# A second dense pass that ends at step 112, with the gates of the last tiles placed beside the sampled tile's rows

## What was changed

The second pass's blocks stand in steps 61 to 111 instead of 61 to 123. The dense addition for tiles 4 to 6 moves from step 124 to step 114. The gates of tiles 4, 5 and 6 begin at steps 115, 116 and 117 instead of 125, 126 and 127, and that of tile 0 comes last, at step 121 instead of 120; the gates of tiles 7 and 8 begin one step earlier. Buffers change with it: the last gates use the block and chunk buffers, which are free by then, instead of the ring of gathered rows, and there are four sets of gate statistics instead of three.

```diff
--- before.py
+++ after.py
@@ -156,7 +156,7 @@
 W_GROUPS = 32 * len(DENSE)
 
 W_STEPS = ((96, 0, 9), (32, 17, 29), (32, 33, 45), (32, 49, 57))
-V_STEPS = ((10, 60), (61, 124))
+V_STEPS = ((10, 60), (61, 112))
 
 
 def share(n, steps, t):
@@ -186,11 +186,11 @@
 
 
 LATE_AT = 59
-ADD_AT = {60: 0, 124: 1}
-FOLD_AT = TAIL
-GATES = (1, 2, 3, 7, 8, 0, 4, 5, 6)
-BEGIN = (63, 68, 73, 97, 113, TAIL, TAIL + 5, TAIL + 6, TAIL + 7)
-LAST = 6
+ADD_AT = {60: 0, 114: 1}
+FOLD_AT = TAIL + 1
+GATES = (1, 2, 3, 7, 8, 4, 5, 6, 0)
+BEGIN = (63, 68, 73, 96, 112, 115, 116, 117, TAIL + 1)
+LAST = 5
 END = BEGIN[-1] + 5
 
 
@@ -1812,7 +1812,7 @@
             stage = sb("weight_stage", [P, CHUNKS, PIECE, EB])
             vb = sb("v_blocks", [P, 4, D])
             wc = sb("w_chunks", [P, 2, GROUP * P, EB])
-            gst_all = sb("gate_stats", [P, 3, 8])
+            gst_all = sb("gate_stats", [P, 4, 8])
             g_ple = sb("g_ple_sb", [P, KD])
 
 
@@ -1834,7 +1834,7 @@
             after_choice = (sco2[:, :, :].rearrange("p r t -> p (r t)"), sco[:, 0, :, :].rearrange("p r t -> p (r t)"))
 
             def gst_of(n):
-                return gst_all[:, n % 3, :]
+                return gst_all[:, n % 4, :]
 
             def ple_of(n):
                 return after_choice[n % 2][:, 0:PLE]
@@ -1842,20 +1842,23 @@
             def pleT_of(n):
                 return after_choice[n % 2][:, PLE:2 * PLE].rearrange("p (k t) -> p k t", k=PB)
 
+            wc_flat = wc[:, :, :, :].rearrange("p n t r -> p (n t r)")
+
             def junk_of(n):
-                return rows[:, 0, :] if n >= LAST else cT[:, :, :].rearrange("p k t -> p (k t)")
+                return wc_flat[:, 0:D] if n >= LAST else cT[:, :, :].rearrange("p k t -> p (k t)")
 
             def en_of(n):
-                return rows[:, 1, :] if n == LAST + 1 else en
+                return {LAST + 1: vb[:, 0, :], LAST + 2: vb[:, 1, :]}.get(n, en)
 
             def enT_of(n):
-                return rows[:, 2, :].rearrange("p (k t) -> p k t", k=KD) if n == LAST + 1 else cT[:, :, :]
+                own = {LAST + 1: vb[:, 2, :], LAST + 2: vb[:, 3, :]}
+                return own[n].rearrange("p (k t) -> p k t", k=KD) if n in own else cT[:, :, :]
 
             def y_of(n):
-                return rows[:, n - LAST + 2, :] if n > LAST else hs[:, GROUP, :]
+                return c[:, n - LAST - 1, :] if n > LAST else hs[:, GROUP, :]
 
             def pp_of(n):
-                return rows[:, 5, :] if n == LAST + 1 else pp
+                return {LAST + 1: wc_flat[:, D:2 * D], LAST + 2: wc_flat[:, 2 * D:3 * D]}.get(n, pp)
 
             LATE = KD + 6
 
@@ -2172,8 +2175,8 @@
                         act.wait_ge(s["acc_done"], i - 6)
                     if n == 0:
                         act.wait_ge(s["late_in"], 16 * LATE)
-                    if n == LAST:
-                        act.wait_ge(s["acc_done"], 3)
+                    if n >= 4:
+                        act.wait_ge(s["y_ready"], n - 3)
                     gst, junk = gst_of(n), junk_of(n)
                     ac.activation(junk[0:r, :], h_of[i][0:r, :], ACT.Square, accum_out=gst[0:r, 0:1])
                     act.drain()
@@ -2196,8 +2199,8 @@
                     y, pp = y_of(n), pp_of(n)
                     if 0 < n <= LAST:
                         act.wait_ge(s["y_out"], 16 * n)
-                    if n > LAST + 1:
-                        act.wait_ge(s["sum_ready"], n - 1)
+                    if n == LAST + 3:
+                        act.wait_ge(s["sum_ready"], LAST + 1)
                     for b in range(2):
                         src = in_psum(f"gate{b}", n)
                         ac.activation(y[0:r, b * 512:(b + 1) * 512], src[0:r, :], ACT.Sigmoid).then_inc(s["sm_sb"], 1)
@@ -2329,8 +2332,8 @@
                     dve.wait_ge(s["gate_rms"], n + 1)
                     if i == 0:
                         dve.wait_ge(s["sm_sb"], JOBS["fold", 1] + 1)
-                    if n > LAST + 1:
-                        dve.wait_ge(s["sm_ps"], JOBS["enT1", n - 2] + 1)
+                    if n == LAST + 3:
+                        dve.wait_ge(s["sm_ps"], JOBS["enT1", LAST] + 1)
                     gst, en = gst_of(n), en_of(n)
                     v.reciprocal(gst[0:r, 2:3], gst[0:r, 1:2])
                     dve.drain()
```

## The computation

```python
def peer(x, wq, keys1, keys2, u_tab, v_tab):
...
        act = jax.nn.gelu(jnp.einsum('td,thkd->thk', xb, u_tab[expert]).astype(jnp.float32), approximate=False)
        return jnp.einsum('thk,thkd->td', (gate * act).astype(xb.dtype), v_tab[expert])
...
    h = h + peer(rmsnorm(h, norm_ffn), peer_wq, keys1, keys2, peer_u, peer_v)
    gate = jax.nn.sigmoid((rmsnorm(h, norm_ple) @ ple_gate).astype(jnp.float32))
    h = h + ((p_l @ ple_in).astype(jnp.float32) * gate).astype(h.dtype)
...
    y_prompt = rmsnorm(hp, norm_final)
    y_sample = rmsnorm(hs, norm_final)
```

## Where the time went without the edit

| what | before |
|---|---|
| median of three runs | 4143.58 us (4125.28 to 4144.04) |
| the profiled execution's own time | 4147.56 us |
| its span | 4145.5 us |
| PE busy | 3403.4 us (82%) |
| DVE busy | 2903.8 us (70%) |
| ACT busy | 1150.0 us (28%) |
| POOL busy | 1775.4 us (43%) |
| gathers' queue (q0) | 762.41 MB, 48.9% of the DMA engines' span |
| SyncE's and ScalarE's transfers (q1) | 421.53 MB, 28.2% |

### One profiled run, no edit

How to read it: one execution, slowest core, us unless ns; L and a number is a source line. 1 busy time by engine, 2 the same in 40 slices (tenths; PEclk the granted TensorE clock), 3 DMA queues, 4 the chain that set the end, 5 groups by cost and what they waited for, 6 DMA issues and landing times.

```text
span 4145.5 us, 45952 instructions
## 1 busy us (share of the span) xinstructions
PE 3403.4 (82%) x16154; PEld 2686.3 (65%) x16154; DVE 2903.8 (70%) x6533; ACT 1150.0 (28%) x2662; POOL 1775.4 (43%) x1503
## 2 busy tenths in 40 slices
PE   5667998888887777775659999999996998888898
PEld 3557887787776767674646776766873665555554
DVE  0422375979898789876898886986886767777742
ACT  1214242333323232316970331332420100010013
POOL 3100004333435635563246554644555655555520
PEclk8579998999998888886659999999997999999998
DMA  7742438676967987897779999999999999999970
GB/s 175 231 150 94 163 123 309 248 304 236 347 246 295 378 302 274 302 373 300 247 281 399 379 365 377 379 387 340 388 370 356 381 376 398 398 398 398 397 259 19
DMA packets 433631, 1258.26 MB, mean 304 GB/s; under 512 B 61271, under 2 KB 178551, under 8 KB 405738
## 3 DMA queue, kind: packets, MB, share of 16 engines
q0 software_dynamic: 209232, 762.41, 48.9%
q1 hardware_dynamic: 209786, 421.53, 28.2%
q10 hardware_dynamic: 14384, 71.40, 4.4%
HBM read 1194.11 MB, written 86.15 MB: 309 GB/s over the span
## 4 chain that ended last, share of the span: by engine, by line
PE 31%; DMA 16%; ACT 5%; ACTq 1%; issue 1%; DVE 0%; SPq 0%; POOL 0%; DVEq 0%; POOLq 0%
PE pbank L2035 23%; DMA v_blocks<-in_peer_v_dram 15%; PE pbank L2064 3%; ACT late_sb L2151 2%; PE pbank L2003 2%; PE pbank L2020 2%; ACT late_sb L2153 1%; ACTq L2152 1%; PE pbank L2070 1%; SPq L1926 0%; DMA expert_rows<-in_peer_u_dram,slot_data 0%; PE pbank L389 0%; DMA weight_stage<-h_after_mixer 0%; ACT cT_sb L2189 0%; DVE late_sb L2313 0%
## 5 line engine op out<-in xcount | busy, mean ns | idle before, releaser
L341 POOL DMA_INDIRECT expert_rows<-in_peer_u_dram,slot_data x1088 | 1393.9, 1281 | 1870.2 <-DVE slot_data L403 1122.8
L2035 PE MATMUL pbank<-v_blocks,w_chunks 128*128 128x512 f32 x3072 | 1413.7, 618 | 201.8 <-DMA v_blocks<-in_peer_v_dram 145.9
L403 DVE CUSTOM_DVE_ANT_0 expert_rows<-expert_rows,c_three 128x1024 f32<-128x1024 f32 x1088 | 1288.6, 1222 | 242.9 <-DMA expert_rows<-in_peer_u_dram,slot_data 231.5
L2035 PEld LDWEIGHTS pbank<-v_blocks,w_chunks 128*128 128x128 f32 x3072 | 941.9, 310 | 620.3 <-issue 262.7
L2301 DVE SCALAR_TENSOR_TENSOR late_sb<-expert_rows,slot_data,late_sb 128x1024 f32<-128x1024 f32 x320 | 411.5, 1286 | 153.1 <-DMA expert_rows<-in_peer_v_dram,slot_data 149.9
L341 POOL DMA_INDIRECT expert_rows<-in_peer_v_dram,slot_data x320 | 329.6, 1030 | 247.0 <-DVE late_sb L2301 215.4
L2020 PE MATMUL pbank<-late_sb 128*128 128x128 f32 x1536 | 274.1, 339 | 85.1 <-ACT late_sb L2153 57.0
L2020 PEld LDWEIGHTS pbank<-late_sb 128*128 128x128 f32 x1536 | 250.7, 245 | 132.0 <-issue 122.5
L2313 DVE TENSOR_SCALAR late_sb<-iota,slot_rows 128x128 f32<-128x128 f32 x768 | 218.4, 369 | 135.3 <-ACT slot_rows L2142 67.7
L2151 ACT ACTIVATE late_sb<-iota,slot_rows 128x128 f32<-128x128 f32 x768 | 243.4, 390 | 9.3 <-ACT weight_stage L2160 4.5
L971 PE MATMUL mbank<-cT_sb,w_ring 128*128 128x128 f32 x1536 | 192.2, 290 | 31.4 <-DMA w_ring<-relaid_weights 31.4
(11 more groups left out here) (406 smaller groups left out, 4189.8 us busy)
## 6 DMA issues: line engine op xcount, KB each, us to landing
w_ring<-relaid_weights SPq DMA_DIRECT2D x168, 1024.0 KB, 7.8
v_blocks<-in_peer_v_dram SPq DMA_DIRECT2D x256, 512.0 KB, 13.9
w_chunks<-spread_weights SPq DMA_DIRECT2D x64, 768.0 KB, 25.6
spread_weights<-weight_stage ACTq DMA_DIRECT2D x12, 2048.0 KB, 10.4
spread_weights<-late_sb ACTq DMA_DIRECT2D x12, 2048.0 KB, 10.2
late_sb<-relaid_weights ACTq DMA_DIRECT2D x20, 1024.0 KB, 9.1
expert_rows<-in_peer_u_dram,slot_data POOLq DMA_INDIRECT x1088, 9.4
w_ring<-in_w_in_dram SPq DMA_DIRECT2D x9, 1024.0 KB, 7.9
```

The costliest lines, as they stand in the source:

```text
L341: nc.gpsimd.indirect_dma_start(rows[:, n % RING, :], None, u_tab if kind == "u" else v_tab, bass.IndirectOffsetOnAxis(ap=idx[:, at:at + 1] ...
L403: nc.vector.tensor_tensor_reduce(out=rows[:, n % RING, :], in0=rows[:, n % RING, :], in1=c[:, i % 3, :], scale=1.0, scalar=0.0, op0=ALU.mu ...
L2035: m = t_.matmul(bank[2 * i + b][:, :], wc[:, k % 2, i * P:(i + 1) * P, r], vb[:, n % 4, b * 512:(b + 1) * 512], start=(e == 0), stop=(e == ...
```

## Forecast, written ahead of the run

The prediction took blocks and gathers to compete for full DMA engines, and summed the last block's end, five gates, waits and closing time: 4024 + 86 + 34 + 9 = 4153. It predicted 4152 us, range 4112 to 4186.

## Timing with the edit

New time over old: 1.0045, so close to no change.

The changed kernel takes 4154.09 us (median of 20 runs, 4137.30 to 4180.66), the kernel before 4139.28 us (20 runs, 4125.28 to 4151.50). The ratio is 1.0045, 95% interval 1.0032 to 1.0059: about 0.45% slower, some 15 to 19 us.

A forecast was written before the change was run, and what follows sets the result against it.

The forecast's parts named there:

- three chances: Whole kernel: faster by over 0.5% 0.22, within 0.5% 0.43, slower by over 0.5% 0.35.
- the sum: Whole kernel: last block's end 4024, five gates 86, tail waits 34, after the last product 9, giving 4153 us.
- the 19 blocks: Second dense pass: VectorE must wait for some 19 blocks more, 19 x 5.2 = 99 us without gathering.
- the rows left over: Behind the last block: forty gathered rows of 1.28 us remain.
- late rows: Rival: time is lost while VectorE waits and no rows are gathered, so the last come late; no chance given.
- The strongest way to the other side: Dense pass: blocks alone on DMA, TensorE's idle time 40 us less, pass ends near 3985, kernel 4113 us; faster 0.22.
- The share of 0.36: Old dense pass: after the gathers, DMA falls to a share of 0.36, from 1.04 while expert rows are gathered.
- The wait between the norms of tiles 4 and 5: Tail: eight gathered rows keep TensorE waiting some 14 us between the gates of tiles 4 and 5.
- The other waits: Tail: fold, norm and transposes of the sampled tile, now last, and the other transposes cost about 20 us.
- The five gates: Behind the last block: five gates stand where three stood, 5 x 17.2 = 86 us.

## Looking back

### Why the prediction was right

The forecast was 4152 us, some 7 us above the old span it started from, by a dense pass that ends earlier and a tail behind its last block that grows by more. Measured were 4154.09 us against 4139.28 us, ratio 1.0045 (1.0032 to 1.0059). The likeliest of the three chances had been no change beyond 0.5%; the ratio lies just inside, and its interval reaches over the edge. The way in which the time moves was right and so was the mechanism; that 4152 and 4154 lie 2 us apart is partly luck. That span, 4145.5 us in the profiled execution, is 6 us above the old median of 4139.28, and the sum put the rise at about half of the 15 to 19 us that were measured: it had the pass 3 us too long and the tail 12 us too short.

**The main cause.** The change moves work of TensorE behind the last block and takes none of it away, and the longer tail has new waits of TensorE in it, more than the pass saves. From the first dense addition to the end, the trace gives 1012.2 us before and 1028.6 after. The second dense pass ends 45 us sooner (932 to 888 us), of which 34 us are the gates of tiles 8 and 0, which only moved behind it. The tail behind the last block grows by 61 us (80 to 141). In it TensorE is idle 38.3 us instead of 18.5, and 25 of the 38 lie in two places. Ahead of tile 4's products 22.4 us pass (13.5 before), because VectorE adds eight gathered rows between the norms of tiles 4 and 5, and tile 4's products stand behind tile 5's transposes. Ahead of the sampled tile's, now last, 11 us pass with fold, norm and transposes in the open. In the pass TensorE is idle 11 us less, so its idle time grows by 8.4 us in all. The other 8.0 of the 16.4 us are busy time for the same 1,990 matmul records: some 2 us are products at a lower clock (below), and the rest is about the 5 us by which TensorE's busy time in the same work differs among these traces (783 to 788 us for the pass in six of them). With the norms of tiles 4 to 6 put together ahead of those rows, the kernel took 1.0018 of the old time (1.0006 to 1.0030) instead of 1.0045 (1.0032 to 1.0059), with a tail of 130 us.

**The pass.** The sum put its end at 4024 instead of 4066 us, 42 us sooner; the trace has 45. It held that VectorE would wait 99 us longer, with no rows gathered, for the 19 blocks now asked for earlier. Its waits for gate sums while rows were still to be gathered rose from 12.0 to 115.6 us, which is 104 more. They stood at the sums of tiles 2, 3 and 7; at tile 8's sum and at the dense addition, where the forecast also had them, there was none.

**What VectorE's waits cost.** The forecast counted the rows left over but put no price on their being late, without saying how firm that was. In the longest of these waits, 66 us, the DMA share fell to 0.53, so late rows were the rival. With tile 7's sum put ten steps later that wait vanished, but VectorE then waited 54 us at the dense addition; its waits came to 104.9 us instead of 115.6, and the kernel took 1.0066 of the old time (1.0039 to 1.0092): nothing was won. That run moved the waits and hardly shortened them. Against late rows speaks the tail: the sampled tile's last row is added at 4073.2 us, and the fold that needs it runs at 4095.6, right behind tile 6's products, so the rows had 22 us to spare; and the norms put together won 11 us though the last row came within 2 us of where it did, counted from the first dense addition. The slack is there only because gates stand beside the rows: with the earlier blocks alone, TensorE had no products for 47.5 us while the last rows were added.

**The strongest way to the other side** was that blocks alone on the DMA engines would save TensorE 40 us of idle time, for 4113 us. Its idle time in the pass fell only from 107 to 96 us, and its waits for blocks from 102.2 to 92.8. The old pass had such a stretch already, at its end. Windows of the kernel before (us, busy us of PE, PEld, DVE, ACT and POOL, clock, DMA share, GB/s), beside gathers and behind them:

```profile
3600.00:3700.00 100.00, 79.47 (x177) 52.38 (x177) 71.63 (x58) 5.18 (x13) 56.61 (x55) 0.90 1.04 397
4000.00:4050.00 50.00, 49.23 (x121) 26.55 (x120) 0.90 (x2) 7.70 (x19) 0.00 (x0) 1.00 0.23 72
```

TensorE is idle 20.5 of 100 us beside gathers and 0.8 of 50 us behind them. The old pass ran 69 us behind its last gathered row (from 3996.6 to 4065.6 us), which with 12 us of VectorE's waits makes 81 us without gathers. The changed pass has 116 us of waits and no such end. So the stretches in which rows are gathered beside blocks shrank from about 851 to 772 us. In the old pass TensorE was idle for about 12% of them; by an estimate from that, 79 us less are worth some 10 us, which fits the 11 measured. The share of 0.36 that the forecast read as "after the gathers" is of a window that begins before the last rows; behind them it is lower, 0.23 between 4000 and 4050 us.

**The tail was undersized.** The sum had 129 us behind the last block, the trace has 141. The wait between the norms of tiles 4 and 5 was put at 14 us; the whole stretch is 22.4. Besides the eight rows (10.9 us) it holds the wait for ScalarE, which takes tile 4's square sum only after tile 8's products, and tile 8's gate sum. The other waits (20 us in the sum) took 16.5. The five gates were put at 86 us and took 91.2, because the products behind these two stretches are slower. The sum took 13.73 us for the larger part of every gate; the old tail had one slow one as well, tile 4's with 16.15 us. Windows of the changed kernel (us, busy us of PE, PEld, DVE, ACT and POOL, clock, DMA share, GB/s) show it:

```profile
3999.00:4016.40 17.40, 17.39 (x40) 7.47 (x40) 13.95 (x14) 3.19 (x5) 10.95 (x10) 1.00 0.82 286
4016.40:4038.80 22.40, 5.26 (x20) 3.71 (x20) 17.93 (x18) 11.97 (x32) 9.96 (x9) 0.56 0.67 241
4038.80:4046.00 7.20, 7.19 (x12) 3.16 (x13) 6.74 (x6) 0.23 (x1) 5.68 (x6) 0.70 0.97 341
4046.00:4054.90 8.90, 8.90 (x22) 3.95 (x21) 8.27 (x9) 1.88 (x2) 7.02 (x6) 1.00 0.99 371
```

In tile 8's products the granted clock is 1.00, the upper of the engine's two levels (2.4 GHz). In the 22.4 us behind them, with 5.3 us of matmuls, it is 0.56, near the lower one (1.2 GHz), and it is back at 1.00 only within tile 4's products: they take 16.10 us against 13.97 for tile 8's. The sampled tile's, behind 11 us with 3.4 us of matmuls, take 16.20 us. The Trainium skill, page "TensorE: Matmul & The Clock Gate", section "What's actually happening", says that the array's clock halves when it has been idle and returns under work; this trace agrees, with 0.56 and 1.00. The price here is 2.1 to 2.2 us a time.

**What each part of the change does.** The earlier blocks alone, in the old order of gates, gave 1.0127 (1.0093 to 1.0160): the pass of 898 us was as short as the change's within 10 us, but the last rows, the sampled tile's gate and three more gates followed one after another in a tail of 170 us. The new order alone, with the blocks at their old steps, gave 1.0020 (1.0003 to 1.0037): 21 us off the pass, 31 onto the tail. Against that new order alone, the changed kernel's earlier blocks take 23 us off the pass (911 to 888) and put 30 onto the tail (111 to 141). So the earlier blocks need the gates beside the rows, and even then the tail takes more than the pass gives.

**Still open.** Putting the sampled tile's fold and norm ahead of tile 6's products gave 1.0029 (1.0014 to 1.0045); its tail is 3 us shorter, which the timing does not tell from the changed kernel. What the wait ahead of the last gate costs is thus read from the trace (11 us) and not confirmed by a run. Whether the norms together and a hidden fold would bring the old time back was not tried. No run took VectorE's waits away, so what the gathers would win from that time is open too.

### What to carry to other kernels

Where one engine's work fills a stretch, moving a stage forward on it moves the rest back: count that engine's idle time on both sides of the move, not the time at which the stage ends. Before giving other work to an engine that feeds such a tail, look at what stands between two of its short feeding operations in program order; here eight rows of 1.3 us between two norms were about half of a stretch of 22 us without products. And compare single traces from the last mark that the change does not touch: here the part ahead of it differed by up to 32 us among eight executions, while the times behind it followed the timed ratios within 8 us.

### What the runs showed of the hardware

A lower DMA share need not mean that TensorE lacks work: in a wait of VectorE of 66 us it was 0.53 and TensorE was busy for 62 of the 66 us, where beside gathers, at 1.04, it was busy for 79 of 100. Moved to another place, the wait came back as 54 us, and the time from the first dense addition differed by 4 us. And a stretch with little work for TensorE costs more than its length: behind 22.4 us with 5.3 us of matmuls (granted clock 0.56), and behind 11 us with 3.4 us of them (0.75), the next products took 16.1 to 16.2 us instead of 14.0.
